# RWKV front of a two-layer hybrid decoder: raw x transposed, norm and mixes made tile by tile, key projection first and contraction-outer, weights in 0.5 MB units, decay summed as logs

**Profiler page.** The page is one execution under the profiler, slowest core; times in us unless marked ns, Lnnn a source line. Parts: engine busy times, 40 slices in busy tenths (PEclk is TensorE's granted clock), DMA queues, the critical chain, the costliest instruction groups (busy, mean ns, idle before and its releaser), DMA issues.

```text
span 1673.0 us, 25440 instructions
## 1 busy us (share of the span) xinstructions
PE 1611.3 (96%) x9944; PEld 1333.9 (80%) x9944; DVE 1251.6 (75%) x994; ACT 975.8 (58%) x815; POOL 47.0 (3%) x26
## 2 busy tenths in 40 slices
PE   4999898999999999899999999999999999999997
PEld 2776885788889887778888888888888888888886
DVE  4566336777558345598898899898898888888896
ACT  2311121555443454477777777777777777777774
POOL 1000500000000000000000000000000000000100
PEclk9999899999999999899999999999999999999999
DMA  4446311755645453399999999999999999999992
GB/s 170 151 149 231 126 54 52 268 185 183 220 155 201 173 199 107 136 402 420 363 385 384 366 397 387 345 414 371 356 422 371 355 409 364 375 390 372 398 408 87
DMA packets 70178, 472.64 MB, mean 283 GB/s; under 512 B 7136, under 2 KB 7264, under 8 KB 17248
## 3 DMA queue, kind: packets, MB, share of 16 engines
q1 hardware_dynamic: 66080, 456.55, 70.9%
q10 hardware_dynamic: 2880, 10.91, 1.6%
q0 software_dynamic: 1152, 4.19, 0.6%
HBM read 451.71 MB, written 19.92 MB: 282 GB/s over the span
## 4 chain that ended last, share of the span: by engine, by line
PE 93%; DVE 5%; issue 1%; ACT 1%; DMA 0%; DVEq 0%; ACTq 0%
PE ps L1475 90%; PE ps L2013 1%; DVE mem L1104 1%; DVE pairs_r L984 0%; DVE mem L998 0%; PE ps L2005 0%; DMA h<-x 0%; DVE workr L1394 0%; PE ps L1494 0%; DVE mem L1090 0%; DVE pairs_r L1394 0%; PE ps L1486 0%; PE ps L1671 0%; DVE workr L947 0%; ACT work L773 0%
## 5 line engine op out<-in xcount | busy, mean ns | idle before, releaser
L1475 PE MATMUL ps<-pairs_r,workr 128*128 128x512 f32 x2856 | 661.8, 390 | 3.3 <-DVE workr L1235 1.7
L1475 PEld LDWEIGHTS ps<-pairs_r,workr 128*128 128x128 f32 x2856 | 534.9, 188 | 114.9 <-issue 2.4
L1475 PE MATMUL ps<-workr 128*128 128x512 f32 x2024 | 483.6, 393 | 1.6 <-DVE workr L1363 1.6
L1475 PEld LDWEIGHTS ps<-workr 128*128 128x128 f32 x2024 | 375.6, 188 | 79.0 <-issue 2.1
L1394 DVE TENSOR_TENSOR workr<-ring,workr 128x2048 fp32r<-128x2048 f32 x167 | 380.7, 2289 | 55.1 <-ACT workr L856 54.9
L1394 DVE TENSOR_TENSOR pairs_r<-ring,pairs_r 128x2048 fp32r<-128x2048 f32 x165 | 374.4, 2288 | 21.3 <-ACT pairs_r L856 19.0
L856 ACT ACTIVATE pairs_r<-ring 128x2048 fp32r<-128x2048 f32 x165 | 316.8, 1920 | 115.3 <-PE ps L1475 105.0
L856 ACT ACTIVATE workr<-ring 128x2048 fp32r<-128x2048 f32 x167 | 319.2, 1916 | 43.9 <-PE ps L1475 35.8
L1475 PE MATMUL ps<-mem 64*64 64x64 f32 (+8 forms) x3384 | 249.6, 265 | 28.8 <-DVE mem L998 11.1
L1475 PEld LDWEIGHTS ps<-mem 64*64 64x64 f32 (+5 forms) x3384 | 191.6, 153 | 84.3 <-issue 60.0
L984 DVE TENSOR_TENSOR pairs_r<-ring,pairs_r 128x2048 fp32r<-128x2048 f32 x68 | 155.8, 2292 | 110.7 <-ACT pairs_r L644 109.6
(11 more groups left out here) (223 smaller groups left out, 618.9 us busy)
## 6 DMA issues: line engine op xcount, KB each, us to landing
ring<-mstream SPq DMA_DIRECT2D x336, 1024.0 KB, 7.1
ring<-pstream SPq DMA_DIRECT2D x65, 1024.0 KB, 4.9
mem<-rstream SPq DMA_DIRECT2D x10, 2048.0 KB, 8.3
sent<-work SPq DMA_DIRECT2D x1, 6144.0 KB, 20.1
back<-work SPq DMA_DIRECT2D x1, 6144.0 KB, 35.3
back<-work ACTq DMA_DIRECT2D x8, 512.0 KB, 8.5
work<-sent ACTq DMA_DIRECT2D x7, 512.0 KB, 7.8
h<-x SPq DMA_DIRECT2D x1, 1024.0 KB, 6.0
```

The costliest lines, as they stand in the source:

```text
L1475: ins = nc.tensor.matmul(*args, **kw)
```

**Old kernel.**

| | us |
|---|---|
| median of 3 (lowest to highest) | 1674.19 (1673.64 to 1678.54) |
| span of the profiled execution | 1673.0 |
| TensorE matmul busy | 1611.3 (96%) |
| VectorE busy | 1251.6 (75%) |
| ScalarE busy | 975.8 (58%) |
| GpSimd busy | 47.0 (3%) |
| TensorE's share of the chain that ended last | 93% |

**Task.**

```python
u = rmsnorm(x, norm_mix[0])              # x: (1, 256, 1024) float32
dx = token_shift(u) - u
xr, xw, xk, xv, xa, xg = (u + dx * mu[i] for i in range(6))
r, k, v = xr @ wr, xk @ wk, xv @ wv      # 1024 x 1024 each
w = -softplus(-(w0 + tanh(xw @ w1) @ w2)) - 0.5
a = sigmoid(a0 + (xa @ a1) @ a2)         # ranks 64, 64 and 160
g = sigmoid(xg @ g1) @ g2
kk = l2_normalised_per_head(k * k_k)     # 16 heads of 64
k = k * (1 + (a - 1) * k_a)
decay = exp(-exp(w))                     # = exp(-exp(-0.5) * sigmoid(w0 + ...))
...
# scan over time per head: S = S * decay + (S @ -kk) (x) (kk * a) + v (x) k;  y = S @ r
# group norm, bonus, gate, wo; then dense SwiGLU, retention, top-2-of-8 expert SwiGLU, final norm
```

**Patch.** The change touches the front of layer 0 and little else. The raw x is transposed as its two halves arrive, while ScalarE sums the squares; the inverse root is spread as a row by a matmul with ones, and VectorE then makes the normed tile, the token difference and the key mix tile by tile. The key projection is first and runs over the contraction tiles in its outer loop, into four banks; the value projection likewise. The order is key, small ranks, per-head sums of squares, decay and a, gate, value, receptance. Projections of 64 output columns, of 64 rows and of 32 rows are interleaved over different parts of the array. Weights come as units of 0.5 MB through a ring of eight. The decay is summed as logs by a scan that restarts in each chunk, and ScalarE takes the exponential of the sum and of its negative, in place of a product scan and a reciprocal on VectorE.

```diff
-        uT_r, dxT = fm(blk(0)), fm(blk(1))
-        mix = [fm(blk(2)), fm(blk(3))]
+        uP = mem[:, 3 * SLOT:3 * SLOT + KT * (T + 1)].rearrange("p (k t) -> p k t", k=KT)
+        dxT = fm(blk(8))
+        MR, MW, MK, MV, MA, MG = range(6)
+        mix = [fm(blk(n)) for n in (3, 13, 12, 2, 10, 11)]
         kT, rT, aT = blk(4), blk(5), blk(6)
-        dT, d1T, gT, giT = blk(7), blk(8), blk(11), blk(7)
+        dT, restart, gT, giT = blk(7), blk(5), blk(11), blk(7)
...
-        lor, sg1, sg2 = lora_sb[:, 0:T], lora_sb[:, T:2 * T], lora_sb[0:32, 2 * T:3 * T]
+        lor, sg1, sg2 = (lora_sb[:, n * T:(n + 1) * T] for n in range(3))
...
-        J_T1, J_G1, J_W, J_A, J_G, J_K, J_SS, J_V = 0, 1, 2, 6, 10, 14, 20, 26
-        J_R = (18, 19, 24, 25)
+        J_K, J_T1, J_G1, J_SS, J_WA, J_G, J_V, J_R, J_END = 0, 4, 5, 7, 11, 19, 23, 27, 31
...
+            for t in range(TT):
+                sp.dma_start(hv[:, t, :], x[:, t, :]).then_inc(s_x[t], 16)
+            for i in range(R_UNITS):
+                n = i - R_RING
+                if 0 <= n < KT - 1:
+                    sp.wait_ge(s_kt, n + 1)
...
+                    sp.wait_ge(s_vt, n - KT - 5)
+                elif n == 2 * KT + 5:
+                    sp.wait_ge(s_pj, J_V + 4)
...
+                else:
+                    k, w = (i, 2) if i < KT else (i - KT - 6, 6) if i < 2 * KT + 6 else (i - 2 * KT - 6, 4)
+                    sp.dma_start(r_unit(i).rearrange("p (c n) -> p c n", c=2),
+                                 rstream[w:w + 2, :, k * 512:(k + 1) * 512].rearrange("c p n -> p c n")
+                                 ).then_inc(s_ra[i % R_RING], 16)
+            sp.wait_ge(s_nil, 1)
+            for rows_, done in ((sent, s_zero), (back, s_yw)):
+                sp.dma_start(rows_.rearrange("(p i) (b d) -> p (i b) d", p=P, b=2),
+                             nil.unsqueeze(1).to_broadcast([P, 2 * (NI + 1), 512])).then_inc(done, 16)
...
+            link(nc.gpsimd.memset(restart, 1.0))
+            nc.gpsimd.memset(restart.rearrange("p (c t) -> p c t", t=CH)[:, :, 0:1], 0.0).then_inc(s_rs, 1)
...
+            a.dma_start(cst[:, :], consts).then_inc(s_id, 16)
+            a.dma_start(par[:, :], params).then_inc(s_c, 16)
+            a.preload_act_table(ACT.Sqrt)
...
-                a.wait_ge(s_x, 16)
                 for t in range(TT):
-                    act_f(xn0[:, t, :], hv[:, t, :], ACT.Square, accum_out=ss[:, t:t + 1]).then_inc(s_ss, 1)
+                    a.wait_ge(s_x[t], 16)
+                    act_f(sq0[:, t, :], hv[:, t, :], ACT.Square, scale=1.0 / 32.0, accum_out=ss[:, t:t + 1]).then_inc(s_ss, 1)
...
+            def store(j, dst, q, function=ACT.Copy):
+                act_f(dst[:, q * 512:(q + 1) * 512], take(j), function).then_inc(s_pe, 1)
+            for q in range(4):
+                store(J_K + q, kT, q)
             b = take(J_T1)
             act_f(lor[0:64, :], b[0:64, 0:T], ACT.Tanh)
             act_f(lor[64:128, :], b[64:128, 0:T], ACT.Copy).then_inc(s_pe, 1)
-            b = take(J_G1)
-            act_f(sg1, b[:, 0:T], ACT.Sigmoid)
-            act_f(sg2, b[0:32, T:2 * T], ACT.Sigmoid).then_inc(s_pe, 1)
-            for base, dst, v in ((J_W, dT, V_W0), (J_A, aT, V_A0)):
-                for q in range(4):
-                    b = take(base + q)
+            a.wait_ge(s_kkr, 1)
+            act_f(sqT, kkT, ACT.Square).then_inc(s_sq, 1)
+            act_f(sg1, take(J_G1)[:, 0:T], ACT.Sigmoid).then_inc(s_pe, 1)
+            b = take(J_G1 + 1)
+            for r in range(4):
+                ins = act_f(sg2[32 * r:32 * r + 32, :], b[0:32, 0:T], ACT.Sigmoid)
+            ins.then_inc(s_pe, 1)
+            for q in range(4):
+                store(J_SS + q, sqT, q, ACT.Sqrt)
+            for q in range(4):
+                for j, dst, v in ((J_WA + 2 * q, dT, V_W0), (J_WA + 2 * q + 1, aT, V_A0)):
+                    b = take(j)
                     for i in range(2):
                         k = 2 * q + i
                         ins = act_f(fm(dst)[:, k, :], b[:, i * T:(i + 1) * T], ACT.Sigmoid, bias=vec(v, k))
                     ins.then_inc(s_pe, 1)
...
             for q in range(4):
                 b = take(J_G + q)
                 act_f(gtok[:, q % 2, (q // 2) * 512:(q // 2 + 1) * 512], b, ACT.Copy).then_inc(s_pe, 1)
...
             a.wait_ge(s_g, 1)
...
+            act_f(giT, gT, ACT.Exp, scale=math.exp(-0.5)).then_inc(s_gi, 1)
+            a.wait_ge(s_gi, 1)
+            act_f(gT, gT, ACT.Exp, scale=-math.exp(-0.5)).then_inc(s_ge, 1)
             for q in range(4):
                 b = take(J_V + q)
                 act_f(vtok_r[:, q % 2, (q // 2) * 512:(q // 2 + 1) * 512], b, ACT.Copy).then_inc(s_pe, 1)
+            for q in range(4):
+                store(J_R + q, rT, q)
...
+            v.wait_ge(s_ss, 2)
+            V.tensor_scalar(rstd[:, 0:2], ss[:, 0:2], EPS, None, ALU.add).then_inc(s_ms, 1)
+            root(0)
+            v.wait_ge(s_id, 16)
+            root_diagonals(0)
+            v.wait_ge(s_c, 16)
+            v.wait_ge(s_pad, 1)
+            root_row(0)
+            def normed(k):
+                if k % 2 == 0:
+                    v.wait_ge(s_nt, k // 2 + 1)
+                V.scalar_tensor_tensor(out=uP[:, k, 1:T + 1], in0=ps[:, 4 + k // 2, (k % 2) * T:(k % 2 + 1) * T],
+                                       scalar=vec(V_NM0, k), in1=rrow, op0=ALU.mult, op1=ALU.mult).then_inc(s_u, 1)
+            def difference(k):
+                v.wait_ge(s_u, k + 1)
+                V.tensor_tensor(dxT[:, k, :], uP[:, k, 0:T], uP[:, k, 1:T + 1], ALU.subtract).then_inc(s_dx, 1)
+            def mixed(n, k):
+                v.wait_ge(s_dx, k + 1)
+                V.scalar_tensor_tensor(out=mix[n][:, k, :], in0=dxT[:, k, :], scalar=vec(V_MU + n, k),
+                                       in1=uP[:, k, 1:T + 1], op0=ALU.mult, op1=ALU.add).then_inc(s_mx[n], 1)
+            for k in range(KT + 2):
+                if k < KT:
+                    normed(k)
+                if 0 < k <= KT:
+                    difference(k - 1)
+                if k > 1:
+                    mixed(MK, k - 2)
+            for k in range(KT):
+                mixed(MW, k)
+                mixed(MA, k)
+            for n in (MG, MV, MR):
                 for k in range(KT):
-                    ins = V.scalar_tensor_tensor(out=mix[m % 2][:, k, :], in0=dxT[:, k, :], scalar=vec(V_MU + row, k),
-                                                 in1=uT_r[:, k, :], op0=ALU.mult, op1=ALU.add)
-                ins.then_inc(s_mix, 1)
-                if m == 3:
-                    v.wait_ge(s_d, 1)
-                    v.wait_ge(s_pz, 2)
-                    d0 = dT.rearrange("p (c t) -> p c t", t=CH)[:, :, 0:1]
-                    link(V.tensor_copy(d1T.rearrange("p (c t) -> p c t", t=CH)[:, :, 0:1], d0))
-                    link(V.memset(d0, 0.0))
-                    V.tensor_tensor_scan(gT, dT, d1T, 0.0, ALU.mult, ALU.add).then_inc(s_g, 1)
-                    v.wait_ge(s_g, 1)
-                    V.reciprocal(giT, gT)
-                    V.tensor_copy(gC.unsqueeze(2), gT.rearrange("p (c t) -> p c t", t=CH)[:, :, CH - 1:CH])
-                    for k in range(KT):
-                        ins = V.tensor_scalar(fm(kmT)[:, k, :], fm(aT)[:, k, :], 1.0, vec(V_KA, k),
-                                              ALU.subtract, ALU.mult)
-                    link(ins)
+                    mixed(n, k)
...
             link(V.tensor_tensor(kkT, kkT, sqT, ALU.mult))
+            v.wait_ge(s_pe, J_WA + 7)
+            v.wait_ge(s_rs, 1)
+            V.tensor_tensor_scan(gT, restart, dT, 0.0, ALU.mult, ALU.add).then_inc(s_g, 1)
+            v.wait_ge(s_pe, J_WA + 8)
+            for k in range(KT):
+                ins = V.tensor_scalar(fm(kmT)[:, k, :], fm(aT)[:, k, :], 1.0, vec(V_KA, k), ALU.subtract, ALU.mult)
+            link(ins)
+            link(V.scalar_tensor_tensor(out=kmT, in0=kmT, scalar=1.0, in1=kT, op0=ALU.add, op1=ALU.mult))
             link(V.tensor_tensor(aT, kkT, aT, ALU.mult))
...
+            v.wait_ge(s_gi, 1)
...
+            v.wait_ge(s_ge, 1)
+            V.tensor_copy(gC.unsqueeze(2), gT.rearrange("p (c t) -> p c t", t=CH)[:, :, CH - 1:CH])
+            v.wait_ge(s_pe, J_G + 4)
...
-            v.wait_ge(s_pe, J_R[3] + 1)
+            v.wait_ge(s_pe, J_END)
             V.tensor_tensor(A3[:, :, 1, :], c3(rT), c3(gT), ALU.mult).then_inc(s_AR, 1)
...
             def transposes_x():
-                pe.wait_ge(s_xn, 2)
-                for q in range(4):
-                    for k in (2 * q, 2 * q + 1):
-                        for t in range(TT):
-                            ins = nc.tensor.transpose(ps[:, q, (k % 2) * T + t * P:(k % 2) * T + (t + 1) * P],
-                                                      xn0[:, t, k * P:(k + 1) * P], ident)
-                    ins.then_inc(s_nt, 1)
+                for t in range(TT):
+                    pe.wait_ge(s_x[t], 16)
+                    for k in range(KT):
```

(266 more changed lines are left out.)

32 lines of the change are left out of this document (4 added, 28 removed).

**Effect.** Faster: a run takes 1.2% less time than it did.

The changed kernel took 1653.48 us (1651.33 to 1657.05, four runs) where the kernel before took 1674.31 us beside it: a ratio of 0.9876, 95% interval 0.9865 to 0.9888. The profiled execution after is the quickest of the four (1651.33 us, span 1649.7 us), so differences between the two traces come to 23.3 us and not to 20.8.

The account below looks back on a forecast made before the run. TensorE was taken to bound the front. The front ending 23 us earlier, with 7 us given back behind it, was put at a net gain of about 17 us: 1657 us, between 1649 and 1666.

Parts of the forecast that it names:

- The front was to end near 123 us: Projections of layer 0: key, small ranks, then 55 us of value and receptance end near 123 us, 23 us earlier.
- not at 12.5: Start of the front: the key projection starts near 12.5 us, its first tile needing no scaled copy of x.
- some microseconds at the low clock: Key projection: with some microseconds at the low clock, as at 24.47 us before, it ends near 43 us.
- The interleaving: Small ranks to gate in the front: interleaving column and row groups saves about 10 us of TensorE.
- A stop of some 4 us: Small ranks to gate, about 24 us: some 4 us of it wait for ScalarE's stores and table loads.
- A loss of 7 us: Behind the front: VectorE's receptance work no longer hides; about 18 us to the seeds where it was 10.
- The long reciprocals: VectorE in the front: two long reciprocals, now one, stay off the path.
- The rest follows as before: Everything behind the seeds: unchanged, leaving a net gain of about 17 us.
- The slower outcome: Weight units at half of 210 GB/s hold the front until about 150 us; kernel about 1686 us; slower 0.02.

**Why the prediction was right, and what it had missed.**

The prediction was 1657 us, between 1649 and 1666, and 1653.48 us were measured, well inside the range. The main cause of the gain is double, and the prediction had seen one half. First, the rebuilt front hands over the last projection bank at 127.0 us where it was 146.5; of these 19.5 us, 8.9 are lost again before the core jobs, the small matmuls of the scan, have made their first W store, the VectorE store that marks their start here. Second, the new order moved 12 MB of zero fills out from under the small matmuls of the core, where they had stopped TensorE: with the fills alone moved early, the old kernel took 1665.83 us beside 1675.59, and with the fills alone moved back, the new one took 1667.84. By the ratios to the kernel before the fills are worth 0.65% in the old kernel and 0.69% in the new one, and the front 0.59% where the fills run early and 0.55% where they run under the core jobs: about half each.

- The front was to end near 123 us, 23 us earlier. It ended at 127.0, 19.5 earlier. The key projection started at 15.14 us, not at 12.5: the second half of x landed at 7.6 us, and VectorE's steps for the first tile run from 12.2 to 15.0 us. Of the 19.5 us, 9.3 are the earlier start and 10.2 are less time between the start and the last bank (111.9 in place of 122.0 us). The key projection was to have some microseconds at the low clock; the granted clock was 1.00 from 15 to 43 us, as it was from 20 to 30 us before, so that the rows do not show one, though the first matmuls came at about half the later rate (5, 6 and 11 in three stretches of 2 us from 15 us on). The projection took 29.8 us from its start to the store of its last bank, as forecast.
- The interleaving was to save about 10 us of TensorE. Running two of the three interleaved groups in turn put the last bank 5.2 us later (the pair of 64-column projections 2.6, the gate 2.6); the third was not tried, but its 32 weight loads of 64 rows take 6.02 us in the trace before and 3.32 after, so that the three come to about 8 us, an estimate from these numbers. The Trainium skill (TensorEngine Tiling (Array Packing), Key Properties) says that matmuls on different tiles can run in parallel, and the trace agrees: 3.6 us for the pair interleaved, 6.2 in turn.
- A stop of some 4 us for ScalarE's stores and table loads was forecast; 2.1 us of idle TensorE were seen there, and 1.5 us more that nobody had forecast, a wait for the last weight unit, since receptance reads all eight units for its first tile.
- A loss of 7 us was forecast because VectorE's work on receptance now lies bare behind the last bank: some 18 us from there to the seeds, the last VectorE step before the first W job, where it was 10. By these two figures it should have said 8; it was 17.3 in place of 9.6, or 7.7 us, and 8.9 us up to the first W store, of which 6.9 are a wait of TensorE for the scaled keys. With receptance projected ahead of value the kernel took 1643.61 us and 7.4 of the 8.9 us were gone. The cause is shown, and the size was nearly right.
- The long reciprocals were to stay off the path. They did: the one that is left ends at 74.9 us, while TensorE works on.
- The step that failed is "The rest follows as before". From the first W store to the third the kernel before took 27.3 us and the kernel after 14.9. In the kernel before TensorE stood still three times there, 7.5 us in all, put down to issue (time in which it waited for nothing that the profile shows), and its granted clock fell to 0.58, 0.70 and 0.50 in three of the stretches; the zero fills, which the prediction did not count at all, ran there until about 182 us. Without this part the two other terms, 19.5 and 8.9 us, would have left a gain of 10.6 us, or about 1664 us: in the range, but near its upper end. Measured and not added up, with the fills put back the new kernel took 1667.84 us, above the range; its ratio of 0.9945 gives 1665.1 us beside the 1674.31, just inside. That the forecast of 17 us came so near to the measured 20.8 is in part luck: its own terms were put some 6 us too favourably (17 against 10.6), and a gain of 10 to 12 us that it had put at nothing made up for it.
- The slower outcome, weight units of 0.5 MB that come at half the rate, did not happen: the one wait for a unit was the 1.5 us named above.

What the stops are is argued and not shown. Between one and the next lie 127 matmuls and 127 weight loads, 254 instructions. In the DMA rows of the first and the third of the three stops stands one packet of 0.02 MB on the instruction queue, between 478 packets of the fill in the first; in the second stands none, and one lies in the stretch ahead of it. The Trainium skill (Runtime: NRT & Kernel Launch, Instruction fetch mechanics) says that instructions are fetched by DMA in blocks of 16 KiB, 256 instructions, and that this is mostly hidden. The trace agrees with the size, 53 packets of together 0.87 MB in the whole kernel before, and with "mostly hidden" where the DMA engines are idle: 607 matmuls then ran without a stop. Under the fill a stop cost 0.7 to 3.4 us. The stops did not come at once: the first came some 350 small matmuls after the fill had begun to move at 147.8 us in the kernel before, and some 250 after 138 us with the fills put back; with receptance ahead of value about 200 small matmuls ran from 125.6 to 137.0 us under full DMA engines without one. That it is the packet's turn behind the fill, and not the memory, that makes it late was not tried apart.

**What to carry to other kernels.**

A long stretch of short instructions can be held up by bulk transfers that it has nothing to do with: put transfers that nobody waits for, such as zero fills, under long matmuls or into an idle hole of the queues. When idle time of TensorE is put down to issue, count the instructions between the stops and look at what the queues carry there. And when projections are put in another order, take last the one whose result needs the least work before the next stage; here the swap, with the loops that went with it, brought the third W store 8.8 us forward (155.03 in place of 163.87 us), 7.4 of them between the last bank and the first W store.

**What was not expected of the hardware.**

A stretch of matmuls of 31 ns each (3.95 us for 127) was stopped for up to 3.4 us by transfers that touch none of its data. And TensorE's granted clock stood at its lower level, 0.5 (1.2 GHz), for stretches whose length differed from program to program; figures between 0.5 and 1.00 are windows that hold both levels. It fell behind two of the three stops of the kernel before (0.58 from 166 to 170 us, 0.50 from 182 to 186 us) and stayed at 1.00 behind the other; it fell with the wait of 6.9 us for the scaled keys and stayed low for 4.4 us behind it in the changed kernel and, with gaps, for 16 us with two of the interleavings undone; and with the fills moved early in the old kernel it was 0.70 from 154 to 162 us while TensorE was busy throughout, without any stop ahead of it. Such stretches go with a first W store 1.5 to 3 us later between otherwise equal stretches (13.0 us behind the last bank in the kernel before, 15.0 with the fills moved early). What decides how long they last stays open.
